# K/V projection of the next segment placed inside windowed attention, with Q computed per block

## The edit

K and V have two sets of buffers, one for even and one for odd segments. The projection of the first segment runs ahead; that of the next segment is cut into 20 steps, and one is emitted at every thirteenth head of the attention of the segment in hand. Q is no longer part of it: for block i+1, the load that the residual uses anyway is emitted at head 6 of block i with a second RMS norm, and the 64 matmuls for Q at head 12.

```diff
-            KT2 = C.sb(..., nb=NCK); V = C.sb(..., nb=NCK); QT = C.sb(es, [128, 8, 17 * 128], BF16, nb=17)
+            KT2l = [C.sb(...) for _ in range(2)]; Vl = [C.sb(...) for _ in range(2)]
+            QTb = [C.sb(es, [128, 8, 128], BF16) for _ in range(2)]
+            sqq = C.sb(es, [128, 8, 128], BF16, nb=8); rsq = C.sb(es, [128, 128]); hnq = C.sb(es, [128, 8, 128], BF16)
...
-            for sg in range(NSEG):
+            def passA_steps(sg):
                 s0 = sg * SEG
+                KT2 = KT2l[sg % 2]; V = Vl[sg % 2]
...
-                    if 1 <= i <= 17:
-                        for tq in range(8):
-                            grp(lambda k: wq[:, k, tq * 128:(tq + 1) * 128], lambda k: hn_[:, k, :], 128, lambda: QT[:, tq, (i - 1) * 128:i * 128],
-                                list(wq.bs) + [hn_.b], [QT.bs[i - 1]], scale=0.125)
-                pipeline(NCK, [pa0, pa1])
+                steps = []
+                for st_ in range(NCK + 1):
+                    def f(st_=st_):
+                        if st_ < NCK:
+                            pa0(st_)
+                        if st_ >= 1:
+                            pa1(st_ - 1)
+                    steps.append(f)
+                return steps
+
+            for f in passA_steps(0):
+                f()
+            for sg in range(NSEG):
+                nxt = passA_steps(sg + 1) if sg + 1 < NSEG else []
...
+                def qprep_a(i):
+                    qs0, _ = blk_info(i)
+                    hb_ = h2b[i % 2]
+                    qlo = max(qs0, 0)
+                    if qlo > qs0:
+                        op("dve", lambda e: e.memset(hb_[:], 0.0), [], list(hb_.bs))
+                    P.dma(hb_[:, :, qlo - qs0:128], hs2v[:, :, qlo:qs0 + 128], reads=[hs2B], writes=list(hb_.bs))
+                    rmsnorm(es, hb_, hb_.bs, hnq, hnq.b, 128, pmm[nmm[0] % 2], sqq, rsq); nmm[0] += 1
+
+                def qprep_b(i):
+                    qt = QTb[i % 2]
+                    for tq in range(8):
+                        grp(lambda k: wq[:, k, tq * 128:(tq + 1) * 128], lambda k: hnq[:, k, :], 128, lambda: qt[:, tq, :], list(wq.bs) + [hnq.b], [qt.b], scale=0.125)
...
                 def a0(n):
-                    if hh == 0:
-                        ...  (memset and load of h2b[i % 2])
-                    op("pe", lambda e: e.matmul(ps_[:, 0:384], lhsT=QT[...], rhs=KT2[...], start=True, stop=True), ...)
+                    if hh == 6 and i + 1 <= 17:
+                        qprep_a(i + 1)
+                    if hh == 12 and i + 1 <= 17:
+                        qprep_b(i + 1)
+                    if n % 13 == 6 and nxt:
+                        nxt.pop(0)()
+                    qt = QTb[i % 2]
+                    op("pe", lambda e: e.matmul(ps_[:, 0:384], lhsT=qt[base:base + 64, tq, :], rhs=KT2[...], start=True, stop=True), ...)
...
+                qprep_a(1)
+                qprep_b(1)
                 pipeline(len(iters), [a0, a1, a2, a3, a4, a5, a6])
+                while nxt:
+                    nxt.pop(0)()
```

More of the change, by code:

```diff
@@ L949, in build @@
             NCK = 19
-            KT2 = C.sb(es, [128, 4, NCK * 128], BF16, nb=NCK); V = C.sb(es, [128, NCK, 256], BF16, nb=NCK); QT = C.sb(es, [128, 8, 17 * 128], BF16, nb=17)
+            KT2l = [C.sb(es, [128, 4, NCK * 128], BF16, nb=NCK) for _ in range(2)]; Vl = [C.sb(es, [128, NCK, 256], BF16, nb=NCK) for _ in range(2)]
+            QTb = [C.sb(es, [128, 8, 128], BF16) for _ in range(2)]
             h2c = [C.sb(es, [128, 8, 128], nb=8) for _ in range(2)]; sqc = [C.sb(es, [128, 8, 128], BF16, nb=8) for _ in range(2)]
             rsc = [C.sb(es, [128, 128]) for _ in range(2)]; hnc = [C.sb(es, [128, 8, 128], BF16) for _ in range(2)]
+            sqq = C.sb(es, [128, 8, 128], BF16, nb=8); rsq = C.sb(es, [128, 128]); hnq = C.sb(es, [128, 8, 128], BF16)
             Sb = [C.sb(es, [128, 385]) for _ in range(16)]; Pm = [C.sb(es, [128, 386], BF16) for _ in range(3)]; PT = [C.sb(es, [128, 384], BF16) for _ in range(3)]
@@ L1005, in pa1 @@
                     grp(lambda k: hn_[:, k, :], lambda k: wv[:, k, :], 256, lambda: V[:, i, :], list(wv.bs) + [hn_.b], [V.bs[i]])
-                    if 1 <= i <= 17:
-                        for tq in range(8):
-                            grp(lambda k: wq[:, k, tq * 128:(tq + 1) * 128], lambda k: hn_[:, k, :], 128, lambda: QT[:, tq, (i - 1) * 128:i * 128],
-                                list(wq.bs) + [hn_.b], [QT.bs[i - 1]], scale=0.125)
-                pipeline(NCK, [pa0, pa1])
+                steps = []
[10 more added lines that the diff above has]
+            for sg in range(NSEG):
+                s0 = sg * SEG
+                KT2 = KT2l[sg % 2]; V = Vl[sg % 2]
+                nxt = passA_steps(sg + 1) if sg + 1 < NSEG else []
                 iters = [(i, hh) for i in range(1, 18) for hh in range(16)]
@@ L1035, in a0 @@
                     ps_ = pS[n % 2]
-                    if hh == 0:
[L1037 to L1044, removed]
+                    if hh == 6 and i + 1 <= 17:
[5 more added lines that the diff above has]
+                    qt = QTb[i % 2]
+                    op("pe", lambda e: e.matmul(ps_[:, 0:384], lhsT=qt[base:base + 64, tq, :], rhs=KT2[base:base + 64, hk, (i - 1) * 128:(i + 2) * 128], start=True, stop=True),
+                       [qt.b, KT2.bs[i - 1], KT2.bs[i], KT2.bs[i + 1]], [ps_.b])
                 def a1(n):
```

## What the kernel has to compute

```python
def windowed_gqa(h, w_qkv, w_o, sink):       # h is rmsnorm(h, g)
    qkv = h @ w_qkv                          # 1024 -> 16 q heads, 4 k heads, 4 v heads of 64
    ...                                      # 128-query blocks, each against 384 keys
    s = jnp.einsum('bnqhgd,bnkhd->bnhgqk', qp, kb) * (1.0 / math.sqrt(HEAD_DIM))
    s = s - slopes * dist
    s = jnp.where(mask, s, NEG)
    m = jnp.maximum(jnp.max(s, axis=-1), sink_l)
    p = jnp.exp(s - m[..., None])
    denom = jnp.sum(p, axis=-1) + jnp.exp(sink_l - m)
    o = jnp.einsum('bnhgqk,bnkhd->bnqhgd', p, vb) / denom
    return o @ w_o                           # the caller adds the residual h
```

## The kernel as it stood

| | before |
|---|---|
| median of 2 runs | 16842.6 us (16772.59 to 16912.6) |
| profiled execution | 16792.67 us, span of its slowest core 16791.1 us |
| busy, whole span | PE 54%, DVE 60%, ACT 34%, POOL 14% |
| projection, 11550 to 11760 us | PE 146.17, DVE 50.22, ACT 60.11, POOL 19.16 us busy of 210; granted clock 0.78 |
| attention blocks, 11970 to 12180 us | PE 172.49, DVE 144.20, ACT 139.07, POOL 0 us busy of 210; granted clock 0.62 |

### Its profile

The page is one execution under the profiler, slowest core; times in us unless marked ns, Lnnn a source line. Parts: engine busy times, 40 slices in busy tenths (PEclk is TensorE's granted clock), DMA queues, the critical chain, the costliest instruction groups (busy, mean ns, idle before and its releaser), DMA issues.

```text
span 16791.1 us, 198780 instructions; the slowest of 8 cores (16618.3 to 16791.1 us)
## 1 busy us (share of the span) xinstructions
PE 9005.5 (54%) x56960; PEld 5590.1 (33%) x56960; DVE 10020.8 (60%) x13783; ACT 5629.9 (34%) x13058; POOL 2308.9 (14%) x2162
## 2 busy tenths in 40 slices
PE   4531001222232232226588888677768775777777
PEld 2320000111111111113355555455555543545554
DVE  2222221998998998994355555364746464555555
ACT  1114441222222222221233333364646453343343
POOL 0002221000000000000222222200000002222222
PEclk7665555555555555556788898867666657888888
DMA  3330002000000000005400010111111112000000
GB/s 114 110 96 25 25 30 13 0 0 15 0 0 15 0 0 15 0 0 165 152 28 28 28 35 25 54 33 40 33 37 37 37 33 102 21 28 26 23 28 21
DMA packets 694810, 619.39 MB, mean 37 GB/s; under 512 B 231824, under 2 KB 649616, under 8 KB 688656
## 3 DMA queue, kind: packets, MB, share of 16 engines
q1 hardware_dynamic: 693776, 606.67, 12.1%
HBM read 369.89 MB, written 236.72 MB: 36 GB/s over the span
## 4 chain that ended last, share of the span: by engine, by line
PE 38%; DVE 28%; issue 13%; DMA 9%; ACT 8%; POOL 2%; SPq 1%; DVEq 0%; ACTq 0%; POOLq 0%
PE ps L159 38%; DVE sb L159 28%; ACT sb L159 7%; POOL sb L159 2%; DMA sb<-xs 2%; ACT L159 2%; DMA mixs<-sb 1%; DMA sb<-zs 1%; DMA sb<-s_c_re 1%; DMA ys<-sb 1%; DMA sb<-mixs 1%; SPq L159 1%; DMA sb<-w_up 0%; DMA sb<-w_down 0%; DMA hs<-sb 0%
## 5 line engine op out<-in xcount | busy, mean ns | idle before, releaser
L159 PE MATMUL ps<-sb 128*128 128x344 bf16 (+5 forms) x56960 | 9005.5, 320 | 7776.3 <-DVE sb L159 3567.5
L159 PEld LDWEIGHTS ps<-sb 128*128 128x128 bf16 (+2 forms) x56960 | 5590.1, 113 | 11191.3 <-issue 8893.1
L159 DVE TENSOR_TENSOR sb<-sb 128x1032 f32<-128x1032 f32 (+6 forms) x2921 | 3572.0, 1277 | 1217.3 <-ACT sb L159 1099.6
L159 POOL TENSOR_TENSOR sb<-sb 128x344 bf16<-128x344 f32 (+4 forms) x1962 | 2055.5, 1063 | 8022.4 <-ACT sb L159 3560.7
L159 ACT ACTIVATE sb<-sb 128x385 bf16<-128x385 f32 (+12 forms) x4127 | 2106.6, 526 | 2868.2 <-DVE sb L159 2039.2
L159 ACT ACTIVATE sb<-ps,sb 128x344 f32<-128x344 f32 (+2 forms) x3424 | 1773.1, 549 | 2738.7 <-PE ps L159 2730.0
L159 DVE SCALAR_TENSOR_TENSOR sb<-ps,sb 128x344 f32<-128x344 f32 x4224 | 2279.0, 572 | 442.1 <-ACT sb L159 211.8
L159 ACT COPY sb<-ps 128x344 f32<-128x344 f32 (+2 forms) x2936 | 1272.7, 456 | 3536.7 <-PE ps L159 3314.9
L159 DVE TENSOR_TENSOR sb<-ps,sb 128x384 f32<-128x384 f32 (+3 forms) x2464 | 1347.2, 549 | 1850.8 <-PE ps L159 1848.5
L159 DVE TENSOR_TENSOR_SCAN sb<-sb 128x1032 f32<-128x1032 f32 x576 | 1337.0, 2358 | 4.0 <-ACT sb L159 4.0
L159 DVE RECIPROCAL sb<-sb 128x1 f32<-128x1 f32 (+3 forms) x1259 | 458.3, 364 | 946.0 <-ACT sb L159 945.8
(11 more groups left out here) (12 smaller groups left out, 389.9 us busy)
## 6 DMA issues: line engine op xcount, KB each, us to landing
hs<-sb SPq DMA_DIRECT2D x72, 1376.0 KB, 5.3
sb<-hs SPq DMA_DIRECT2D x140, 512.0 KB, 3.9
sb<-hs SPq DMA_DIRECT2D x44, 1384.0 KB, 8.9
zs<-sb SPq DMA_DIRECT2D x24, 2064.0 KB, 10.3
sb<-w_up SPq DMA_DIRECT2D x32, 1408.0 KB, 8.9
sb<-zs SPq DMA_DIRECT2D x8, 4128.0 KB
sb<-hs SPq DMA_DIRECT2D x24, 1376.0 KB
hs<-sb SPq DMA_DIRECT2D x64, 512.0 KB, 3.4
```

The source lines that it names most:

```text
L159: ins = getattr(e, name)(*a, **k)
```

## On the chip

Change in run time: +5.9%.

The changed kernel took 17914.1 us (median of 13 runs, 17666.15 to 18428.29). Against the kernel before, the ratio is 1.059, with a 95% interval of 1.0509 to 1.067: slower by some 990 us. The ratio leaves out runs in which one die ran at a lower granted clock than the other; the median does not.

What follows compares the result with a forecast made beforehand. Attention's head pipeline, VectorE and ScalarE back to back in program order, was taken as the bound. Added 780 + 410 + 485 = 1675 us, less 840 removed, gives +835 on 16,843: about 17,700 us, range 17,350 to 18,050.

Steps and rivals of the forecast that it cites:

- The head pipeline has no free engine, so inserted work adds nearly its whole chain.: Attention heads: VectorE and ScalarE run back to back in program order; inserted work costs nearly its whole chain unless already-present waits absorb it.
- All engines stand for the query's load, since its buffer is that of a store that has just gone out.: Query norm at head 6: ScalarE, TensorE and VectorE wait for its load, about 6.6 us a block.
- The table loads around the square root lie partly under the waits.: Query norm: the root among exponentials costs table loads of 1.28 us, partly under the waits.
- 11.5 us a block for the query norm in all.: Query norm at head 6: load wait, squares, sum, root and VectorE work, about 11.5 us; 68 times make 780 us.
- About 6 us a block for the Q matmuls.: Q at head 12: 64 matmuls as in the tail, near 6 us, 68 times, 410 us added.
- 8.5 us for each K/V step.: K/V steps among the heads: 57 chunks of a prefetched load, some 8.5 us each, 485 us added.
- 840 us removed with the separate projections.: Separate projection of segments 1 to 3 (247 us each) and Q part of segment 0 (98 us): 840 us removed.
- The way to no slowdown: Store and load land before head 6, projection fills idle TensorE: about 16,800 us; chance of within 2% was 0.08.

## Review

### Why the prediction of about 850 us more was right

The main cause: the change puts a second RMS norm for Q into every block and emits it right behind the load that feeds it. The attention stage grew from 3143.0 to 4192.2 us on a core. With the second norm left out and all else as changed, the stage took 3344.2 us, so 848 of the 1049 us hang on this norm and on the stand for its load. The forecast had the mechanism right and most sizes somewhat small.

- *The head pipeline has no free engine, so inserted work adds nearly its whole chain.* Right. VectorE and ScalarE had been busy 144 and 139 of 210 us before, but among the heads they ran almost without a gap: ScalarE's idle time came in two long waits for each tail (49.3 us in 8 waits for VectorE, 17.9 in 8 for TensorE). With K/V of a segment projected on their own ahead of its attention, the stage took 191 us less than with K/V spread among the heads: 142 us a segment on their own, 196 among the heads. The work was not hidden, it got dearer. TensorE's idle time between heads did not take it up: the inserted matmuls hang on ScalarE, POOL and VectorE, and every engine waits in program order. Not quite the whole chain is added, though: a K/V step cost 9.8 us beside the query norm and 12.5 us with that norm left out, so a part of it had lain under the norm's waits. The Trainium skill, "PSUM — Partial Sum Buffer", section "Engine vs sequencer instructions", says that the queues of ScalarE, VectorE and GpSimd are strict FIFO. The trace agrees: ScalarE stood 14.39 us (some 7 of them for the tail) ahead of the squares that needed the load, and the exponential behind them, which waited for nothing itself, ran only after the norm's root.
- *All engines stand for the query's load, since its buffer is that of a store that has just gone out.* Right, and a little too small: 6.6 us a block were forecast, without a working. With the norm moved from head 6 to head 13, and the load left at head 6, a block took 41.6 us instead of 49.6, which makes 8.0; VectorE stood 3.94 us ahead of the norm's reciprocal and not 12.18. In the chain of waits of the changed kernel the store (3.18) and the load (3.91) stand one behind the other.
- *The table loads around the square root lie partly under the waits.* This is the part of the norm's chain that was left out of the sum. The chain has one load of 1.28 us open, ahead of the root; the load back lies beside VectorE's reciprocal and scaling. With a linear function in place of the root a block took 1.6 us less, and the stage, with the K/V norms, 244 us less. The Trainium skill, "ScalarE: Activation LUTs", section "What ACT_TABLE_LOAD costs", gives 1283 ns for the load and about 1380 ns more for a drain at each switch. The trace agrees with the load, 1283 ns; of the drain it shows nothing at this place, the root started 0.01 us after its table load had ended.
- *11.5 us a block for the query norm in all.* Too small: 15.0, since a block took 34.6 us with that norm left out and 49.6 with it (some 0.7 of it is a higher granted clock in the run without the norm, 0.70 against 0.62). The wait, by what moving the norm gave back, was 8.0 and not 6.6, and the open table load is most of the rest.
- *About 6 us a block for the Q matmuls.* Right: blocks without the second norm took 34.6 us, 5.6 more than the 29.0 before. The forecast had put the same matmuls at 5.8 us a chunk in the old projection. By these numbers moving Q gained nothing, but its old cost is an estimate that no run measured.
- *8.5 us for each K/V step.* Somewhat small: a block with one step took 10.7 us more than one without, and over all 20 steps of a segment the mean is 196 / 20 = 9.8.
- *840 us removed with the separate projections.* Somewhat small: from the first store of a segment to that of the next it was 767 us before, 274 more than 17 blocks of 29.0. Three of them make 821 us. In the first segment, whose projection still runs ahead but without Q, the first block's store came 271 us after the first load of the stage instead of 346, with 20.6 us of query work already in that block: near 95 more.

By these numbers the sum is 68 x 15.0 + 68 x 5.6 + 60 x 9.8 - 916 = 1073 us, for 68 blocks and 60 K/V steps; 1049 were measured. The sum only sorts the measured block times into parts and is no second proof. Nor do the parts come back one by one: leaving out the norm gave 848 us and not 1020. The forecast had 835. Its norms were 240 us too small and its K/V steps 103; Q was 29 too large, and what it took off was 76 too small, which made up for a part.

The way to no slowdown, that the store and load land before head 6 is reached, did not come true: the load went out 3.26 us after the store and its data were in use 7.35 us after it, while head 6 follows the tail at once (the seven-step pipeline emits a tail between heads 5 and 6 of the next block). The place of the load in the code did not decide when it left. In the kernel before it stands 11 heads behind that store and went out 3.74 us after it; in the changed kernel it stands right behind it and went out 3.26 us after it. In both it waited for the buffer: in 12 blocks of each kernel SyncE's queue waited 12 times for such a store to land. What the change moved is the first use of the data, from the next tail to this place. A third buffer for the residual would let the load go before the store; no run tried it.

### What to carry to other kernels

Before work is put "into the gaps" of a software pipeline, follow its chain over all engines. Each engine keeps program order, so here one wait for a load stopped TensorE for 9.89, VectorE for 12.18 and ScalarE for some 7 us a block, whatever their busy shares had said. The first consumer of a load has to stand behind it by the whole travel, including that of a store that must leave the buffer first; here 7 heads of distance gave back 8.0 us of 49.6 a block. A projection that is cut up and needs its input normalised a second time must pay for that norm: here leaving it out gave back 848 us, more than the three projections were worth that had been taken away (3 x 274 = 822 us).

### What the runs showed of the hardware

The FFN stages differed between runs and cores with the same code. On core 2 the FFN of layer 1, with its weight load, took 2948 us in the changed kernel and 3272 in the one whose attention norms have a linear function in place of the square root; the window of the latter:

```profile
14510.00:17740.00 3230.00, 2516.51 (x13608) 1534.06 (x13608) 1606.56 (x2657) 1091.44 (x2000) 712.96 (x732) 0.73 0.09 30
```

The same 13608 matmuls stood at 2516.51 us instead of 2165.15, at a mean granted clock of 0.73 instead of 0.85, which is a mean over the two levels of 1.2 and 2.4 GHz. Ahead of that stage TensorE had less idle time than in the changed kernel, if anything (3948 us of attention at 0.65 against 4192 at 0.62). What sets the difference stays open; no run here was made for it.
